# The block inverse of a gated DeltaNet layer: one carry and three row steps instead of two merging levels

### Which function is being tuned?

```
A = where(strict, (kb @ kc^T) * decay, 0)                       # strictly lower, per chunk
sol = triangular_solve(A, [vb, kb * exp(gc)], unit_diagonal)    # (I + A) sol = rhs
def step(state, ...):                                           # scan over the chunks
    v_new = u - w @ state
    out   = (q * exp(gc)) @ state + qk @ v_new
    state = state * exp(g_last) + k_dec^T @ v_new
```

### Which lines change?

`low` loses its diagonal blocks (four memsets on POOL, one per block row, chained by `low_cut`) instead of being masked twice. With D for the block-diagonal inverse and N for what is left of `low`, the inverse is D + (DN)D + (DN)(DN)D + (DN)(DN)(DN)D, made by Horner's rule. `carry` makes DN once per unit (transposed, in `xm`); `first_rows` gives D + DN D, `second_rows` D + DN times that, `last_rows` the inverse. The sums of the first two steps go into `part_inv`, which takes the place of `low1`; no sum is kept in both orientations. 48 products per head take the place of 60, three ACT evictions that of six, four memsets that of two products of 128x1536. DVE still makes six adds of 512 columns before those of the `fin` loop.

```diff
@@ program
-        masks = sb("masks", [P, 3, P])
+        masks = sb("masks", [P, 1, P])
-        low1 = take(NU, P)
+        part_inv = take(NU, P)
@@ PE, head
-                def first_x(g):
+                def carry(g):
                     pe.wait_ge(inv_t_out, G0 + (g + 1))
                     if g > 1:
-                        pe.wait_ge(x1_out, G0 + (g - 1))
+                        pe.wait_ge(carry_out, G0 + (g - 1))
                     for j in range(4):
-                        mm = pe.matmul(psum[2 + g % 2][:, j * P:(j + 1) * P], low1[:, 4 * g + j, :],
+                        mm = pe.matmul(psum[2 + g % 2][:, j * P:(j + 1) * P], low[:, 4 * g + j, :],
                                        inv_t[:, 4 * g + j, :], start=True, stop=True)
+                def first_rows(g):
+                    pe.wait_ge(carry_out, G0 + (g + 1))
                     if g > 1:
+                        pe.wait_ge(first_out, G0 + (g - 1))
+                    for j in range(4):
+                        u = 4 * g + j
+                        mm = pe.matmul(psum[4 + g % 2][:, j * P:(j + 1) * P], xm[:, u, :], inv[:, u, :],
+                                       start=True, stop=True)
+                    mm.then_inc(first_made, 1)
+                def second_rows(g):
+                    pe.wait_ge(first_out, G0 + (g + 1))
+                    if g < 2:
+                        pe.wait_ge(inv_t_out, G0 + UNIT_GROUPS)
+                    else:
+                        pe.wait_ge(second_out, G0 + (g - 1))
...
+                        mm = pe.matmul(psum[6 + g % 2][:, j * P:(j + 1) * P], xm[:, u, :], part_inv[:, u, :],
+                                       start=True, stop=True)
+                    mm.then_inc(second_made, 1)
+                def last_rows(g):
+                    pe.wait_ge(second_out, G0 + (g + 1))
+                    if g < 2:
+                        pe.wait_ge(first_out, G0 + UNIT_GROUPS)
+                    else:
                         pe.wait_ge(fin_out, G0 + (g - 1))
...
-                        a, b = (xm, inv) if back else (inv, xm)
+                        a, b = (xm, part_inv) if back else (part_inv, xm)
-                pe.wait_ge(low1_done, h + 1)
-                first_x(0)
-                first_x(1)
+                pe.wait_ge(low_cut, h * NB + NB)
+                carry(0)
+                carry(1)
                 for g in range(UNIT_GROUPS):
-                    first_vw(g)
+                    first_rows(g)
                     if g + 2 < UNIT_GROUPS:
-                        first_x(g + 2)
+                        carry(g + 2)
                     if h and g == 1:
                         turn_outputs(h - 1)
                 if more:
                     turn_keys(h + 1, 0)
-                pe.wait_ge(low2_done, h + 1)
-                second_x(0)
+                second_rows(0)
                 if more:
                     turn_keys(h + 1, 1)
-                second_x(1)
+                second_rows(1)
                 for g in range(UNIT_GROUPS):
-                    second_f(g)
+                    last_rows(g)
                     if g + 2 < UNIT_GROUPS:
-                        second_x(g + 2)
+                        second_rows(g + 2)
@@ DVE, head
+                def add_rows(g, made, base, out):
+                    u = slice(4 * g, 4 * g + 4)
+                    dve.wait_ge(made, G0 + (g + 1))
+                    dve.tensor_tensor(part_inv[:, u, :], inv[:, u, :],
+                                      psum[base + g % 2].rearrange("p (j t) -> p j t", j=4), ALU.add).then_inc(out, 1)
                 for g in range(UNIT_GROUPS):
-                    dve.wait_ge(vw_made, G0 + (g + 1))
-                    dve.tensor_tensor(inv_t[:, u, :], inv_t[:, u, :],
-                                      psum[4 + g % 2].rearrange("p (j t) -> p j t", j=4), ALU.add)
-                    dve.tensor_tensor(inv[:, u, :], inv[:, u, :],
-                                      psum[6 + g % 2].rearrange("p (j t) -> p j t", j=4),
-                                      ALU.add).then_inc(vw_out, 1)
+                    add_rows(g, first_made, 4, first_out)
...
+                for g in range(2):
+                    add_rows(g, second_made, 6, second_out)
                 if more:
                     convolve(h + 1, 2, 0, 2)
-                dve.wait_ge(vw_out, G0 + UNIT_GROUPS)
...
                     mv.then_inc(fin_out, 1)
+                    if g == 0:
+                        add_rows(2, second_made, 6, second_out)
@@ ACT, head
-                act.wait_ge(vw_made, h * UNIT_GROUPS + UNIT_GROUPS)
-                for g in range(UNIT_GROUPS):
-                    take_group(g, x2_made, 2, xm, x2_out)
-                    if more and g == 0:
-                        take_keys(h + 1, 1)
                 if more:
+                    take_keys(h + 1, 1)
@@ POOL, front
-                if h:
-                    pool.wait_ge(x1_made, h * UNIT_GROUPS)
-                pool.tensor_tensor(low1, low, masks[:, 1:2, :].broadcast_to([P, NU, P]),
-                                   ALU.mult).then_inc(low1_done, 1)
-                pool.wait_ge(low1_done, h + 1)
                 pool.wait_ge(blocks_stored, h * 64 + 64)
-                pool.tensor_tensor(low, low, masks[:, 2:3, :].broadcast_to([P, NU, P]),
-                                   ALU.mult).then_inc(low2_done, 1)
+                pool.wait_ge(inv_zeroed, h + 1)
+                for b in range(NB):
+                    r = slice(BLK * b, BLK * b + BLK)
+                    if b:
+                        pool.wait_ge(low_cut, h * NB + b)
+                    pool.memset(low[r, :, r], 0.0).then_inc(low_cut, 1)
+                pool.wait_ge(low_cut, h * NB + NB)
```

More of the change, by code:

```diff
@@ L456, in program @@
         inv_t_out = sem("inv_t_out")
[L457 to L464, removed]
+        low_cut = sem("low_cut")
+        carry_made = sem("carry_made")
+        carry_out = sem("carry_out")
+        first_made = sem("first_made")
+        first_out = sem("first_out")
+        second_made = sem("second_made")
+        second_out = sem("second_out")
         fin_made = sem("fin_made")
@@ L498, in program @@
         consts += [(conv_w[:, :, :, :], d_conv_w), (a_log[:, :], d_a_log),
-                   (dt_b[:, :], d_dt), (onorm[:, :], d_onorm), (masks[:, :, :], d_masks), (own_sel[:, :], d_own_sel)]
+                   (dt_b[:, :], d_dt), (onorm[:, :], d_onorm), (masks[:, :, :], d_masks[:, 0:1, :]), (own_sel[:, :], d_own_sel)]
         N_CONST = len(consts)
@@ L854, in head @@
                     mm.then_inc(inv_turned, 1)
-                def first_x(g):
+                def carry(g):
                     pe.wait_ge(inv_t_out, G0 + (g + 1))
                     if g > 1:
-                        pe.wait_ge(x1_out, G0 + (g - 1))
-                    for j in range(4):
-                        mm = pe.matmul(psum[2 + g % 2][:, j * P:(j + 1) * P], low1[:, 4 * g + j, :],
[L863 to L885, removed]
+                        pe.wait_ge(carry_out, G0 + (g - 1))
                     for j in range(4):
@@ L888, in second_x @@
                                        inv_t[:, 4 * g + j, :], start=True, stop=True)
-                    mm.then_inc(x2_made, 1)
-                def second_f(g):
-                    pe.wait_ge(x2_out, G0 + (g + 1))
-                    pe.wait_ge(vw_out, G0 + UNIT_GROUPS)
+                    mm.then_inc(carry_made, 1)
+                def first_rows(g):
+                    pe.wait_ge(carry_out, G0 + (g + 1))
                     if g > 1:
+                        pe.wait_ge(first_out, G0 + (g - 1))
[10 more added lines that the diff above has]
+                        pe.wait_ge(second_out, G0 + (g - 1))
+                    for j in range(4):
+                        u = 4 * g + j
+                        mm = pe.matmul(psum[6 + g % 2][:, j * P:(j + 1) * P], xm[:, u, :], part_inv[:, u, :],
[6 more added lines that the diff above has]
+                    else:
                         pe.wait_ge(fin_out, G0 + (g - 1))
@@ L1896, in head @@
                 for g in range(UNIT_GROUPS):
-                    take_group(g, x1_made, 2, xm, x1_out)
+                    take_group(g, carry_made, 2, xm, carry_out)
                     if g == 1 and h:
```

1 line of the change is left out of this document (removed).

### Where does the old version spend its time?

One profiled execution on the slowest core, in us unless ns is written; L12 is line 12 of the kernel. 1 busy time (PEld: TensorE's weight loads), 2 busy tenths in 40 slices (PEclk: granted clock), 3 DMA queues, 4 the chain that ended last, 5 costly groups with the idle time before them and its releaser, 6 DMA issues. The chain is left out here.

```text
span 1646.6 us, 19643 instructions; the slowest of 8 cores (1635.9 to 1646.6 us)
## 1 busy us (share of the span) xinstructions
PE 1351.0 (82%) x7331; PEld 1135.1 (69%) x7331; DVE 935.0 (57%) x1706; ACT 605.2 (37%) x1493; POOL 374.1 (23%) x180
## 2 busy tenths in 40 slices
PE   2379999999989998998579677878787878887776
PEld 1268877787877787776456567767676767767566
DVE  4413245323532254224568796888888887788743
ACT  3133333333333333333133433444444444444322
POOL 1311112011211112110333531323223232233113
PEclk9789999999999999998689798999999988998688
DMA  6520120021101200111320220212121121112003
GB/s 175 138 66 26 53 63 28 27 65 52 39 26 53 66 26 26 52 27 43 117 90 2 80 80 17 62 29 62 29 61 30 44 47 36 55 31 54 10 4 100
DMA packets 77530, 86.10 MB, mean 52 GB/s; under 512 B 30524, under 2 KB 62044, under 8 KB 77180
## 3 DMA queue, kind: packets, MB, share of 16 engines
q1 hardware_dynamic: 77436, 84.85, 18.5%
HBM read 75.16 MB, written 14.39 MB: 54 GB/s over the span
## 5 line engine op out<-in xcount | busy, mean ns | idle before, releaser
L2030 POOL TENSOR_TENSOR w_lo<-w_raw,w_hi 128x1024 fp32r<-128x1024 f32 (+1 forms) x88 | 209.1, 2377 | 877.7 <-ACT w_hi L1666 877.7
L562 PE MATMUL bank<-h_hi,w_hi 128*128 128x512 f32 x688 | 300.6, 437 | 29.5 <-ACT w_hi L1666 25.0
L562 PE MATMUL bank<-h_hi,w_lo 128*128 128x512 f32 x688 | 275.0, 400 | 0.0
L562 PE MATMUL bank<-h_lo,w_hi 128*128 128x512 f32 x688 | 272.9, 397 | 0.0
L1143 DVE COPY arena<-bank 128x128 f32<-128x128 f32 x96 | 28.0, 291 | 277.2 <-PE bank L656 277.2
L1712 ACT ACTIVATE arena<-bank 128x256 f32<-128x256 f32 (+2 forms) x136 | 52.5, 416 | 312.3 <-PE bank L645 312.3
L562 PEld LDWEIGHTS bank<-h_hi,w_hi 128*128 128x128 f32 x688 | 132.0, 192 | 50.0 <-ACT w_hi L1666 25.4
L562 PEld LDWEIGHTS bank<-h_hi,w_lo 128*128 128x128 f32 x688 | 131.3, 191 | 29.4
L562 PEld LDWEIGHTS bank<-h_lo,w_hi 128*128 128x128 f32 x688 | 132.3, 192 | 19.3
L1132 DVE SCALAR_TENSOR_TENSOR arena<-bank,arena 128x384 f32<-128x384 f32 (+2 forms) x96 | 52.4, 546 | 153.5 <-PE bank L633 124.8
L1419 DVE TENSOR_TENSOR arena<-arena 48x30 f32<-48x30 f32 (+14 forms) x240 | 119.3, 497 | 8.2 <-DMA arena<-blocks 1.7
(11 more groups left out here) (240 smaller groups left out, 2614.5 us busy)
## 6 DMA issues: line engine op xcount, KB each, us to landing
w_raw<-d_wA SPq DMA_DIRECT2D x40, 512.0 KB, 3.8
w_raw<-d_wB SPq DMA_DIRECT2D x40, 512.0 KB, 3.8
arena<-d_xT SPq DMA_DIRECT2D x16, 512.0 KB, 8.9
arena<-gate_rows SPq DMA_DIRECT2D x24, 256.0 KB, 4.5
bias_copies<-bias_rows SPq DMA_DIRECT2D x1, 4608.0 KB
arena<-xch SPq DMA_DIRECT2D x8, 528.0 KB, 4.1
xch<-arena SPq DMA_DIRECT2D x4, 528.0 KB, 5.1
xch<-arena SPq DMA_DIRECT2D x8, 264.0 KB, 3.8
```

Of the source, the lines that this page charges most:

```text
L562: mm = pe.matmul(ps_proj[n][:, :], wt, ht, start=(r == 0), stop=(r == per - 1))
L2030: pool.tensor_tensor(w_lo[:, b, 0:n], w_raw[:, b, 0:n], w_hi[:, b, 0:n].bitcast(F32), ALU.subtract).then_inc(w_lo_done, 1)
```

### How long did it take before?

| | |
|---|---|
| time, median of 3 runs | 1645.82 us (1644.89 to 1647.81) |
| profiled execution, slowest core (7) | span 1646.6 us; no time besides its span is recorded for it |
| spans of the 8 cores | 1635.9 to 1646.6 us |
| busy in the span | PE 82%, DVE 57%, ACT 37%, POOL 23% |
| mean granted clock, dies 0 and 1 | 0.921, 0.920 |

### What was expected?

It took the last-ending wait in each stage of layer B, between PE and DVE, to bound the kernel, neither engine being full. Terms summed to 32.6 us off 1645.8: 1613 us, range 1598 to 1631.

### What happened to the run time?

The edit saved 1.7% of the run time.

The changed kernel takes 1618.98 us (median of 4 runs, 1617.54 to 1621.7), the kernel before beside it 1646.82. The ratio is 0.983, with a 95% interval of 0.981 to 0.985: 28 us faster, where 1613 were forecast (1598 to 1631). A time here is the median of all executions of a kernel, in some of which one die ran slower, while ratios and intervals leave those out, so kernels are compared by their ratios to the kernel before.

A forecast was written before the change was run, and what follows sets the result against it.

The forecast's parts named there:

- Term 1: Scans 0 to 5: without POOL's mask products, PE's pauses (17.9 us) and the lower clock behind them (8.9) go; 26.8 us saved.
- Term 5: Six merges with a next head behind: fewer PE products, but DVE waits 3.3 us where it waited 2.84; 1.9 us lost.
- The rival that the scans give part back: Scans: clock stays low, or another stretched DVE step catches what was won; 1636 us, between 1624 and 1642; chance 20%.
- Term 2: Front of head 0: DVE's value taps no longer stretched, then a wait for the blocks' load; 3.6 us saved.
- Term 3: Scan 6: the first substitution step, 1.05 us in the chain, would take 0.2; 0.8 us saved.
- Term 4: POOL's four new memsets a head: 1.4 to 5.6 us on POOL, no stall of DVE; booked at zero.
- Term 6: Last merge, where DVE has no taps and is a plain relay: scan starts at 1572.7 instead of 1575.51; 2.8 us saved.
- Head 0's merge: Merge of head 0, where `finish` and q taps are missing and ACT's decays come last: 0.5 us gained.

The follow-up runs named there:

- Filler alone: The changed kernel with 24 PE products that nobody reads added behind the last rows of each merge with a next head: 1611.88 us, ratio 0.977.
- the fastest kernel: The changed kernel with value taps moved into the merge's waits, POOL's decayed-key products held until substitution ends, and 8 unread PE products per merge: 1588.18 us.
- the taps: The changed kernel with DVE's value taps of the next head moved between the merge's second adds, nothing added or left out: 1600.23 us, ratio 0.970.

### Why was the prediction right, and where it missed?

With each of the two parts of the change alone, in scans 0 to 5 ("products": POOL's two masked copies or their stand-ins; two numbers are two runs of one kernel):

| us | old merge | new merge |
|---|---|---|
| products | 400.8 | 412.7 |
| memsets | 367.1, 371.5 | 379.4, 378.5 |

*Term 1, the products in the scans: right in its mechanism, and too small.* I took 26.8 us off. The products cost 33.3 with the new merge, and 29 to 34 with the old one. PE's waits for DVE's `rhs` and state update fell by 18.2 us, where 17.9 were counted. With the new merge, over the eight cores, all of PE's idle time in these scans fell by 24.9 us (73.2 to 48.3), and the time at the lower clock by 12.4 (93.3 to 80.9), at half speed, so by an estimate at most 6.2 us of work: together 31 of the 33.3 us.

*Term 5, the merge: its length came near, its effect on the clock was left out. This is the step that failed.* I wrote of the products that PE is spared that "they save nothing", as PE stands idle there anyway, and laid out DVE's row to the end. The sums of that row came out: merges 1 to 6 are 1.5 us longer, forecast was 1.9. The parts did not: DVE's three waits are 0.16, 2.13 and 1.31 us for 0.95, 1.6 and 0.75. And some luck is in the 1.5: DVE's idle time in the six merges rose by 4.0 us, and its busy time fell by 2.5, as POOL's reads of SBUF lay beside it for 9.2 us instead of 13.7 (mean of the cores). But I didn't follow PE's row behind its last product. Its wait of 0.78 us became 3.12, the clock fell, and the first 8 us of each of six scans ran at about 0.59 instead of 0.79 or 1.00. The new merge cost the scans 12 us in one pair of kernels and 7 to 12 in the other, where two runs of the old merge differ by 4.4. Filler alone brought 9 of them back, with the clock at 1.00; the rest isn't separated. 33.3 less 11.9 are the 21.4 of the result. I had priced a pause's clock for the pauses that went, and no pause for what came. Inside the merges PE's clock was lower too: 39 of 111 us at the lower level, for 22 of 110 before, which the forecast, with the clock back before the second products, had not counted.

*The rival that the scans give part back* had named a clock that stays low and a stretched step of DVE. The first came true, at another place, the start of the scan; DVE's steps beside the memsets were not stretched.

*Term 2* (3.6 us) measured 4.8 and 4.6; the next wait was the one named. *Term 3* (0.8) measured 2.0. *Term 4*: the memsets took 0.46 us each and cost nothing in the scans, and neither did four more of all 1536 columns. *Term 6* (2.8) measured 1.6. *Head 0's merge* (0.5) measured 1.0.

So it is partly luck that the time was right: terms 1 and 5 missed in opposite directions, the one by some 6 us too little, the other by 12 too much. And the change's title names the lesser part. The block substitution is worth nothing here by itself: with the same clearing, the old merge gives 1617.2 and 1616.2 us, the new one 1619.0 and 1618.5. All 28 us come with the two products on POOL that became memsets.

What stays open: whether the 3 to 4 us between the two merges are real, and why POOL's reads fall outside the merges in the fastest kernel.

### What carries over to other kernels?

Here a GpSimd instruction that reads SBUF held each two-input VectorE step beside it until it was through itself (2.85 us for a step of 0.24); look for one that only writes, before looking for a smarter algorithm. When a change moves another engine's work ahead of a point where TensorE waits for it, follow TensorE's row to that point too: the idle time may be free, the clock behind it wasn't. Filling such a wait with the other engine's own work (the taps, 19 us) is worth more than the change of algorithm was; filling it with products that nobody reads is second best and still pays.

### What did the runs show of the hardware?

On the slowest cores, a pause of TensorE of 3.1 us ahead of a scan goes with 8 us at a mean granted clock of 0.57 to 0.63, pauses of 0.8 and 1.2 to 1.3 us with 0.79 or 1.00 (at scan 0 of three kernels 0.65 to 0.72), and no pause with 1.00. The Trainium skill (TensorE: Matmul & The Clock Gate, Part 1) puts the low clock as the default state, which activity lifts; the runs with added products agree, 0.59 against 1.00.

A one-input tap of 128x1024 took 2.05 us beside a weight split and then a memset, for 0.75 elsewhere, in the same kernel in which two-input steps ran at full speed beside memsets. The split ended 0.2 us after the tap began, so most of the 1.3 us lost lies beside the memset, of 1.38 us. So it is not the number of inputs alone that decides. The Trainium skill (SBUF — State Buffer, Who interferes with whom) says that VectorE in a two-port mode, which `tensor_scalar` can enter, contends with GpSimd; this row agrees.
